# Cross attention rewritten, its memory work moved into the attention stage, and 16 residual tiles kept on the chip

## The chip, the cores and the metric

One Trainium2 chip, all 8 cores. Each core computes one row of the batch (4096 tokens) and none talks to another. The metric is the device time in microseconds of the slowest core. In the names of the traces PE is TensorE, DVE VectorE, ACT ScalarE, POOL GpSimd and SP SyncE; PEq, POOLq and so on are their queues.

## What is computed

A decoder layer: two kinds of attention on the normalised stream, a cross attention on 256 memory tokens, and a mixture of 32 experts of which each token takes two. The part that changes most is the second line of these three:

```python
x = x + jnp.concatenate([a_out, r_out], axis=-1) @ w_out[l]
x = x + memory_cross_attention(rms_norm(x, cross_norm_g[l]), rms_norm(mem, mem_norm_g[l]), ...)
x = x + hierarchical_moe(rms_norm(x, moe_norm_g[l]), ...)

def memory_cross_attention(h, m, w_q, w_kv, q_qk_g, k_qk_g, w_o):     # 4 heads of 256
    q = rms_norm((h @ w_q).reshape(B, S, CROSS_HEADS, CROSS_HEAD_DIM), q_qk_g)
    kv = m @ w_kv
    k = rms_norm(kv[..., :D_MODEL].reshape(B, M, CROSS_HEADS, CROSS_HEAD_DIM), k_qk_g)
    v = kv[..., D_MODEL:].reshape(B, M, CROSS_HEADS, CROSS_HEAD_DIM)
    s = jnp.einsum('bshd,bmhd->bhsm', q, k) * (CROSS_HEAD_DIM ** -0.5)
    p = jax.nn.softmax(s, axis=-1)
    return jnp.einsum('bhsm,bmhd->bshd', p, v).reshape(B, S, D_MODEL) @ w_o
```

The reference works in float32; the kernel multiplies in bfloat16 and routes in float32.

## The kernel before

The kernel is written by hand for the five engines, with a semaphore for each hand-over, and runs in stages; `join()` lets every engine wait for all others between them. Tokens go in 32 tiles of 128. The program writes each engine's instructions in one fixed order, from a Python list `order` that all engines of a stage share; an engine that waits holds back all that stands behind it in its queue. PSUM has eight banks, given out in that order (`B.use`).

- `tables()` and `phase_a()` (0 to 720 us of the trace): rotary tables, the input projection, the retention, and the attention's queries and keys. GpSimd also starts the conversion of the expert weights, 96 transfers that read 1 MB of float32 and write 0.5 MB of bfloat16 from DRAM to DRAM (`ewb_all`); 31 of them are in this stage.
- `phase_b()` (720 to 1348 us): causal attention in 8 blocks of four tiles, `attn(i)`. Block i has 4 heads times 4i+4 key tiles; TensorE makes scores (`qk`), ScalarE their exponentials `PTt`, TensorE the product with the values (`pv`), VectorE scales it to `a_b`. Beside block i run the four steps of each tile of block i-1, `outs`: load the retention rows `r_b` and the residual `x_t` (step 0), transpose (1, `aoT`), multiply with `w_out` (2 and 3), add, and store to `x1_d`. The generators take turns, one step each, so a block is some 17 rounds. The steps of `outs` all use bank 7. At each `out` step, and each fourth key tile, `pb_pool` issues one of the remaining 65 conversions; each waits for the last but one before it.
- `phase3()` (1348 to 2194 us): the weights are loaded through two staging tiles, scaled and rounded (`load_scaled`); the keys `KcT` and values `Vc` of the memory are made (`mem_*`); then a loop over the 32 tiles in 12 steps, 5 tiles at once, with the router's arithmetic (`experts`, `weights`, `places`) once in four tiles and the token lists written by GpSimd. The residual x2 is stored to `out_d`, the normalised rows to `hm_d`.
- `phase4()` and `phase5()` (2194 to 2758 us): lists, and the experts over gathered rows.
- `phase6()` (2758 us to the end): for each tile, load x2 from `out_d` and the two experts' rows from `y_d`, add with weights, store to `out_d`.

The changed functions follow with their line numbers:

Of the kernel before, what the change touches and what calls it, by code (L numbers as in the profile page):

```python
# [7 lines left out]
F32 = mybir.dt.float32  # L8
BF16 = mybir.dt.bfloat16
I32 = mybir.dt.int32  # L10
# [113 lines left out]
def build_program(S):  # L124
# [50 lines left out]
    with ExitStack() as es:  # L175
# [14 lines left out]
        def sb(name, shape, dt=F32, stack=es):  # L190
            return stack.enter_context(nc.sbuf_tensor("s_" + name, list(shape), dt))
# [5 lines left out]
        cst = sb("cst", [128, NCST])  # L197
# [3 lines left out]
        mask4 = sb("mask4", [128, 4, 128], F32)  # L201
# [4 lines left out]
        gq, gk = sb("gq", [128, 192]), sb("gk", [128, 192])  # L206
        pos_i, pos_f = sb("pos_i", [128, NT], I32), sb("pos_f", [128, NT])
# [597 lines left out]
        def phase_b():  # L805


            with ExitStack() as ps:
# [11 lines left out]
                stage = p2("stage2_", [128, 1024], F32, 4)  # L820
# [7 lines left out]
                for c in range(4):  # L828
                    sp.dma_start(out=stage[c][:], in_=w_out_d[:, 4 + c, :]).then_inc(*wr_ld[c].up(16))
# [9 lines left out]
                NR, NX1 = 4, 5  # L839
# [6 lines left out]

                def outs(tiles):
                    for t in tiles:
                        for st in range(4):
                            yield ("out", t, st)  # L850
                            yield None

# [12 lines left out]
                order = []  # L865
                for i in range(NB):
# [3 lines left out]
                    while gens:  # L870
                        for g in list(gens):
# [4 lines left out]
                            else:  # L876
                                gens.remove(g)
                order += [x for x in outs(range(NT - 4, NT)) if x]

                nth = {}  # L880
                for ev in order:
# [3 lines left out]
                    elif ev[0] == "pv":  # L885
                        _, i, h, j = ev
                        if j == 4 * i + 3:
                            for s in range(4):
                                B.use(("pv", i, h, s), s, s + 1)
                    elif ev[2]:  # L890
# [14 lines left out]
                def pb_sp():  # L905
                    for ev in order:
                        if ev[0] == "out" and ev[2] == 0:
# [7 lines left out]
                            if t == 0:  # L915
                                sp.wait_ge(*z_mk(1))
                                sp.dma_start(out=list_d.rearrange("(p n) o -> p (n o)", p=128), in_=none[:]).then_inc(*z_st.up(16))
                        elif ev[0] == "pv" and ev[2] == 3 and ev[3] == 4 * ev[1] + 3 and ev[1] + 2 < NB:
# [3 lines left out]
                    sp.wait_ge(*z_st.all())  # L922
# [15 lines left out]
                def pb_pe():  # L938
# [6 lines left out]
                    for ev in order:  # L945
# [14 lines left out]
                        elif ev[0] == "pv":  # L960
# [12 lines left out]
                            if j != 4 * i + 3:  # L973
                                mm.then_inc(*pvd.up())
                        else:
# [25 lines left out]
                def pb_act():  # L1001
                    for ev in order:
                        if ev[0] == "qk":
# [6 lines left out]
                            act.activation(out=PTt[m % 4][:, 0:n], in_=B[key][:, 0:n], func=AF.Exp, scale=rsk[:, j, h:h + 1]).then_inc(*B.empties(key))  # L1010
                        elif ev == ("out", 0, 0):
                            act.wait_ge(*w_ld.all())
                            for c in (1, 3):
                                act.wait_ge(*wr_ld[c].all())
                                act.activation(out=w_out[:, 4 + c, :], in_=stage[c][:], func=AF.Copy, scale=gn[:, c:c + 1]).then_inc(*wr_cast[c].up())
# [7 lines left out]
                def pb_dve():  # L1023
                    for ev in order:
                        if ev[0] == "pv":
# [15 lines left out]
                        elif ev == ("out", 0, 0):  # L1041
                            dve.wait_ge(*w_ld.all())
                            for c in (0, 2):
                                dve.wait_ge(*wr_ld[c].all())
                                dve.tensor_scalar(out=w_out[:, 4 + c, :], in0=stage[c][:], scalar1=gn[:, c:c + 1], scalar2=None, op0=ALU.mult).then_inc(*wr_cast[c].up())
# [23 lines left out]
        phase_a()  # L1069
        phase_b()  # L1070
        pkv.close()

        p36 = es.enter_context(ExitStack())
        lg_all = sb("lg_all", [128, NT, 36], F32, p36)
        w12 = sb("w12", [128, 2, NT], F32, p36)
        xidx, yidx, widx = (sb(n, [128, NTS], I32, p36) for n in ("xidx", "yidx", "widx"))
        runs, e_base = sb("runs", [128, 5, 32], F32, p36), sb("e_base", [128, 32], F32, p36)
        b_rt = sb("b_rt", [128, 36], F32, p36)

        def phase3():  # L1080


            with ExitStack() as ps:
                def p3(name, shape, dt=F32, n=None, stack=ps):
# [953 lines left out]
```

## Time and profile before

| | |
|---|---|
| median of 3 runs | 3096.6 us (2976.58 to 3177.27) |
| profiled execution | 2962.28 us |
| its span, slowest core (core 5) | 2960.5 us |
| spans of the 8 cores | 2851.6 to 2960.5 us |
| granted TensorE clock, mean | 0.848 to 0.856 |
| busy: TensorE, VectorE, ScalarE, GpSimd | 63%, 42%, 38%, 32% |

The profiled execution's own time is 1.8 us above its span. All times of the trace are from the start of that span, on the slowest core. Busy shares are means over stages that have different limits, so the stages have to be read one by one.

### The profile page before, as it was taken

The page shows a single profiled execution, that of the slowest core. Times are in us where ns is not written, and L with a number is a line of the kernel's source. Part 1 is how long each engine was busy: PE and PEld are TensorE (multiplying, and loading weights), DVE is VectorE, ACT ScalarE, POOL GpSimd, SP SyncE. Part 2 cuts the span into 40 slices and gives each one's busy share as a digit, 9 for nine tenths or more (in the row PEclk, how much of TensorE's full clock was granted, in tenths as well). Part 3 has the DMA queues.
Part 4 walks back from the last instruction along what each step waited for, and adds up shares of the span by engine and source line. Part 5 has one row for each costly group of instructions (what it writes and reads, how often), then busy time and mean ns, then how long its engine had stood idle before and what let it go on. Part 6 is the DMA issues. An engine that isn't in the chain of part 4 may idle for free.

```text
span 2960.5 us, 46282 instructions; the slowest of 8 cores (2851.6 to 2960.5 us)
## 1 busy us (share of the span) xinstructions
PE 1862.4 (63%) x12561; PEld 1055.0 (36%) x12561; DVE 1246.4 (42%) x3439; ACT 1132.3 (38%) x2439; POOL 948.9 (32%) x1064
## 2 busy tenths in 40 slices
PE   0377777775678898981287777687615777777100
PEld 0133333342445555640144454354412333333000
DVE  5266666665222111111266566566432333323234
ACT  0355656564345676750244343333201222222000
POOL 3166666664000000000023323332225555555000
PEclk9999999997889999995698888788757999989555
DMA  4644444443999996115311221221006775644699
GB/s 126 186 101 101 101 101 101 101 101 82 176 164 162 158 139 145 49 55 153 120 50 44 90 79 37 65 90 44 33 15 214 235 246 167 198 153 156 224 334 368
DMA packets 133349, 389.46 MB, mean 132 GB/s; under 512 B 31962, under 2 KB 57179, under 8 KB 123760
## 3 DMA queue, kind: packets, MB, share of 16 engines
q0 software_dynamic: 60128, 172.66, 26.1%
q1 hardware_dynamic: 59152, 163.51, 17.8%
q10 hardware_dynamic: 13824, 50.34, 4.2%
q8 instruction: 115, 1.88, 0.3%
q14 instruction: 130, 1.06, 0.1%
HBM read 446.13 MB, written 176.72 MB: 210 GB/s over the span
## 4 chain that ended last, share of the span: by engine, by line
PE 32%; DVE 18%; DMA 16%; issue 14%; ACT 7%; another core or an unknown queue 6%; POOL 5%; POOLq 1%; DVEq 1%; ACTq 1%; SPq 1%
PE bank L1862 4%; PE bank L969 4%; DMA s_r_b<-rout_s 4%; PE bank L998 4%; DMA s_y<-y_s 3%; PE bank L955 3%; PE bank L956 3%; PE bank L1422 3%; DMA out<-s_xo 2%; PE bank L1381 2%; PE bank L1877 2%; PE bank L423 2%; DVE s_qc_b L1593 1%; DMA s_wall<-ewb_all,s_widx 1%
## 5 line engine op out<-in xcount | busy, mean ns | idle before, releaser
L1010 ACT ACTIVATE s_PTt<-bank,s_rsk 128x512 bf16<-128x512 f32 (+1 forms) x576 | 354.9, 652 | 219.1 <-PE bank L956 103.0
L423 PE MATMUL bank<-s_w_all,s_xT 128*128 128x512 bf16 (+1 forms) x1280 | 315.1, 405 | 23.1 <-ACT s_xT L511 16.3
L969 PE MATMUL bank<-s_Vaug,s_PTt 128*128 128x129 bf16 x2112 | 223.8, 223 | 26.1 <-ACT s_PTt L1010 25.8
L955 PE MATMUL bank<-s_QT,s_KTn 128*128 128x512 bf16 (+1 forms) x576 | 213.4, 370 | 17.9 <-POOL s_KTo L834 17.9
L1862 PE MATMUL bank<-s_wall,s_XsT 128*128 128x512 bf16 x768 | 209.4, 421 | 21.2 <-DMA s_wall<-ewb_all,s_widx 12.4
L969 PEld LDWEIGHTS bank<-s_Vaug,s_PTt 128*128 128x128 bf16 x2112 | 165.4, 99 | 151.0 <-issue 48.5
L423 PEld LDWEIGHTS bank<-s_w_all,s_xT 128*128 128x128 bf16 x1280 | 129.4, 104 | 193.1 <-issue 83.7
L1381 PE MATMUL bank<-s_cw_q,s_hcT 128*128 128x512 bf16 x512 | 149.2, 455 | 23.9 <-DVE s_hcT L1577 17.1
L1915 DVE TENSOR_TENSOR s_act_b<-bank,s_sa 128x256 bf16<-128x256 f32 x96 | 40.8, 425 | 292.9 <-ACT s_sa L1894 245.8
L1820 POOL DMA_INDIRECT s_wall<-ewb_all,s_widx x96 | 95.2, 992 | 168.6 <-PE bank L1877 82.0
L1877 PE MATMUL bank<-s_wall,s_actT 128*128 128x512 bf16 x384 | 111.6, 418 | 43.6 <-ACT s_actT L1888 32.6
L1951 DVE SCALAR_TENSOR_TENSOR s_xo<-s_y,s_w,s_xo 128x1024 f32<-128x1024 f32 x64 | 82.2, 1284 | 122.8 <-DMA s_y<-y_s 119.0
L998 PE MATMUL bank<-s_w_out,s_aoT 128*128 128x512 bf16 x512 | 127.0, 393 | 8.6 <-DVE s_aoT L1053 4.3
L1422 PE MATMUL bank<-s_cw_o,s_ocT 128*128 128x512 bf16 x512 | 122.0, 393 | 16.2 <-ACT s_ocT L1322 16.1
L1059 DVE TENSOR_TENSOR s_x2t<-bank,s_x2t 128x512 f32<-128x512 f32 x64 | 44.3, 692 | 187.9 <-PE bank L998 184.1
L1053 DVE COPY s_aoT<-bank 128x1024 bf16<-128x1024 bf16 x32 | 22.1, 691 | 235.2 <-PE bank L986 235.2
L1894 ACT ACTIVATE s_sa<-bank 128x256 f32<-128x256 f32 x96 | 36.9, 384 | 214.7 <-PE bank L1862 122.8
L1862 PEld LDWEIGHTS bank<-s_wall,s_XsT 128*128 128x128 bf16 x768 | 74.3, 104 | 116.9 <-issue 60.4
L1301 ACT ACTIVATE s_qc_f<-bank,s_sm 128x512 f32<-128x512 f32 x64 | 41.6, 685 | 180.0 <-DVE s_qc_b L1593 151.4
L1835 POOL DMA_INDIRECT y_s<-s_yt,s_yidx x96 | 95.8, 998 | 44.3 <-issue 30.9
L956 PE MATMUL bank<-s_QT,s_KTr 128*128 128x512 bf16 (+2 forms) x288 | 108.1, 375 | 0.0
L1813 POOL DMA_INDIRECT s_xrow<-hm_s,s_xidx x96 | 98.2, 1023 | 26.9 <-issue 23.5
(341 smaller groups left out, 4192.9 us busy)
## 6 DMA issues: line engine op xcount, KB each, us to landing
s_y<-y_s SPq DMA_DIRECT2D x32, 1024.0 KB, 11.7
s_xt<-x SPq DMA_DIRECT2D x32, 512.0 KB, 5.1
ewb_all<-ew_g POOLq DMA_DIRECT2D x32, 512.0 KB
ewb_all<-ew_u POOLq DMA_DIRECT2D x32, 512.0 KB
ewb_all<-ew_d POOLq DMA_DIRECT2D x32, 512.0 KB
s_x2t<-x SPq DMA_DIRECT2D x32, 512.0 KB, 27.4
x_s<-s_x2t ACTq DMA_DIRECT2D x32, 512.0 KB, 9.3
s_x3t<-x_s SPq DMA_DIRECT2D x32, 512.0 KB, 3.7
```

Source lines behind the costliest of these rows:

```text
L423: mm = pe.matmul(B[key][:, 0:n], lhsT=xT[b][:, c, :], rhs=w_all[:, c, a:a + n], start=(c == 0), stop=(c == 7))
L955: pe.matmul(sv, lhsT=KTn[:, h, ks], rhs=q[:, r0:4, h, :], start=True, stop=False)
L956: mm = pe.matmul(sv, lhsT=(KTr, KTo)[h % 2][:, ks], rhs=q[:, r0:4, 4 + h // 2, :], start=False, stop=j < 4 * i)
L969: mm = pe.matmul(B[key][:, 0:129], lhsT=pt[:, (s - r0) * 128:(s - r0 + 1) * 128], rhs=Vaug[:, j, h, :], start=(j == 0), stop=(j == 4 * i + s))
L998: mm = pe.matmul(B[key][:], lhsT=aoT[b][:, c, :], rhs=w_out[:, c, hh * 512:(hh + 1) * 512], start=(c == 0), stop=(c == 7))
L1010: act.activation(out=PTt[m % 4][:, 0:n], in_=B[key][:, 0:n], func=AF.Exp, scale=rsk[:, j, h:h + 1]).then_inc(*B.empties(key))
L1381: mm = pe.matmul(B[key][:], lhsT=hcT[b][:, c, :], rhs=cw_q[:, c, hh * 512:(hh + 1) * 512], start=(c == 0), stop=(c == 7))
L1422: mm = pe.matmul(B[key][:], lhsT=ocT[b][:, c, :], rhs=cw_o[:, c, hh * 512:(hh + 1) * 512], start=(c == 0), stop=(c == 7))
L1813: pool.indirect_dma_start(out=xrow[n % NX][:], out_offset=None, in_=hm_d[:, :], in_offset=bass.IndirectOffsetOnAxis(ap=xidx[:, tile(n):til ...
L1835: pool.indirect_dma_start(out=y_d[:, :], out_offset=bass.IndirectOffsetOnAxis(ap=yidx[:, tile(n):tile(n) + 1], axis=0), in_=yt[n % NY][:], ...
L1862: mm = pe.matmul(B[key][:].rearrange("p (k f) -> p k f", k=2), lhsT=XsT[n % 3][:, c, :], rhs=wgu[:, :, c, :], start=(c == 0), stop=(c == 7))
L1877: mm = pe.matmul(B[key][:], lhsT=actT[n % 2][:, fc, :], rhs=wdv[:, fc, half * 512:(half + 1) * 512], start=(fc == 0), stop=(fc == 1))
```

## The change

1. In `phase_b` a third generator, `memory()`, takes turns with the other two from block 2 on. Its events make the memory's normalised rows, keys and values; the values are multiplied with the output weights at once (`VO`), so `cw_o` is used only there. Weights of keys and values come by GpSimd transfers that convert (`kv_in`), the query weights by SyncE. Staging and scratch tiles are reused, and `x_t` has 3 buffers, before 5.
2. `phase3` loses its preparation. Its loop is written in rounds, in each of which every engine does fixed steps of up to four tiles. The softmax's sums are a product with ones, their reciprocal is taken over 128x512, and the normalised probabilities `PTn` are multiplied with `VO`. Queries are squared by ScalarE and scaled straight from PSUM; the key gain holds the query gain too. The normalised input is loaded as bfloat16 by GpSimd from `x1_d`. Routing is in four pieces, one to a round.
3. x2 of tiles 0 to 15 stays in `xres` until `phase6`, which loads only the others. The expert rows have 5 buffers and wait for the sum instead of the store.

```diff
-                NR, NX1 = 4, 5
+                NR, NX1 = 4, 3
+                def memory():
+                    for mt in range(2):
+                        yield ("mem", "row", mt)
+                    for _ in range(12):
+                        yield None
+                    for mt in range(2):
+                        yield ("mem", "mT", mt)
+                        yield None
+                    for n in range(2):
+                        for mt in range(2):
+                            yield ("mem", "k", n, mt)
+                            for _ in range(3):
+                                yield None
+                            yield ("mem", "kT", n, mt)
+                            yield None
...
+                    if i >= 2:
+                        gens.append(side)
...
                 def pb_pool():
+                    def kv_in(n):
+                        if n >= 2:
+                            pool.wait_ge(*B.full(("mem", "k", n - 2, 1)))
...
+                        pool.dma_start(out=wkv[n % 2], in_=cw_kv_d[:, :, n * 512:(n + 1) * 512]).then_inc(*d_kv[n % 2].up(16))
                     for ev in order:
+                        if ev[:2] == ("mem", "row"):
+                            kv_in(ev[2])
+                            pool.wait_ge(*mms(ev[2] + 1))
+                            pool.tensor_tensor(out=msm[:, 2:3], in0=msm[:, 1:2], in1=mhalf[:, 0:1], op=ALU.pow).then_inc(*mrs.up())
+                        elif ev[:2] == ("mem", "k"):
+                            m = 2 * ev[2] + ev[3]
+                            pool.wait_ge(*kms(3 * m + 3))
...
+                            pool.tensor_tensor(out=msm[:, 8:10], in0=msm[:, 6:8], in1=mhalf[:, 0:2], op=ALU.pow).then_inc(*krs.up())
+                            if ev[3]:
+                                kv_in(2 + ev[2])
+                        elif ev == ("mem", "v", 3):
+                            pool.wait_ge(*B.full(ev))
+                            pool.dma_start(out=cw_o, in_=cw_o_d[:, :, :]).then_inc(*d_co.up(16))
                         if ev[0] == "out" or (ev[0] == "qk" and ev[3] % 4 == 3):
                             if cast < 96:
...
                 def pb_act():
+                        elif ev[:2] == ("mem", "row"):
+                            mt = ev[2]
+                            act.wait_ge(*d_m(16 * mt + 16))
...
+                            act.activation(out=m_b[mt], in_=m_f, func=AF.Square, accum_out=msm[:, 0:1]).then_inc(*msq.up())
+                            act.wait_ge(*msq.all())
+                            act.wait_ge(*mrs(mt + 1))
+                            act.activation(out=m_b[mt], in_=m_f, func=AF.Copy, scale=msm[:, 2:3]).then_inc(*mbr.up())
...
                 def pb_dve():
+                        elif ev[:2] == ("mem", "k"):
...
+                            dve.wait_ge(*krs(m + 1))
...
 (phase3)
+                PE_ROUND = (("q", 0), ("sum", 1), ("h", 2), ("o", 1), ("qT", 0), ("lg", 2), ("hc", -1), ("s", 0))
...
+                            dve.reciprocal(out=rden[:], in_=B[key][:].rearrange("p (h n) -> p h n", h=4)).then_inc(*B.empties(key))
...
+                            dve.tensor_tensor(out=PTn[t % 2][:], in0=PTc[t % 2][:], in1=rden[:].unsqueeze(2).broadcast_to([128, 4, 2, 128]), op=ALU.mult).then_inc(*pn.up())
...
+                        for lag, piece in ((3, groups), (4, experts), (5, weights), (6, places)):
+                            g = group(r, lag)
+                            if g is not None:
+                                piece(g)
...
 (phase6)
-                            sp.wait_ge(*d_out[b](16 * (t // NB6)))
-                        sp.dma_start(out=xo[b][:], in_=out_d[rows(t), :]).then_inc(*d_xo[b].up(16))
+                            sp.wait_ge(*sm(2 * (t - NB6) + 2))
...
+                        if KEEP <= n < NT:
```

GpSimd's queue in attention, where block 2's first round stands; before and after. `ewb_all<-` is a conversion, `s_stage_<-cw_kv` a load of key weights, `s_msm` holds the memory's mean squares and powers:

```order
463 L934 DMA ewb_all<-ew_g 128x2048
464 L934 DMA ewb_all<-ew_u 128x2048
465 L934 DMA ewb_all<-ew_d 128x2048
466 L934 DMA ewb_all<-ew_g 128x2048
467 L934 DMA ewb_all<-ew_u 128x2048
```

```order
463 L1023 DMA ewb_all<-ew_g 128x2048
464 L1023 DMA ewb_all<-ew_u 128x2048
465 L1023 DMA ewb_all<-ew_d 128x2048
466 L999 DMA s_stage_<-cw_kv 128x8x512
467 L1005 TENSOR_TENSOR s_msm<-s_msm,s_mhalf 128x1
468 L999 DMA s_stage_<-cw_kv 128x8x512
469 L1005 TENSOR_TENSOR s_msm<-s_msm,s_mhalf 128x1
470 L1023 DMA ewb_all<-ew_g 128x2048
```

Row 465 is the 29th conversion of the stage in both. After row 469 come 25 more, then the power for the first key block (row 495), 6, the second (502), 5, and the third (509).

VectorE's queue in the cross attention, some tiles into it. Before, the steps of several tiles follow on each other, with a reciprocal of one column for each head (`s_oc_b` is a head's result, `s_qc_b` the scaled query):

```order
1772 L1603 RECIPROCAL s_sm_2<-bank 128x1
1773 L1605 TENSOR_SCALAR s_oc_b<-bank,s_sm_2 128x256
1774 L1617 TENSOR_SCALAR s_sm_0<-s_sm_0 128x1
1775 L1622 SCALAR_TENSOR_TENSOR s_hm_f<-s_x3t,s_sm_0,s_mg 128x1024
1776 L1611 TENSOR_TENSOR s_x3t<-bank,s_x3t 128x512 x2
```

After, a whole round with the last row of the routing piece ahead of it:

```order
1756 L1619 TENSOR_TENSOR s_r_C_bf<-s_r_OH 128x128
1757 L1689 TENSOR_SCALAR s_sm_2<-s_sm_2 128x1
1758 L1696 TENSOR_SCALAR s_sm_4<-s_sm_4 128x1
1759 L1703 SCALAR_TENSOR_TENSOR s_hm_f<-s_xres,s_sm_2,s_mg 128x1024
1760 L1710 RECIPROCAL s_rden<-bank 128x512
1761 L1718 TENSOR_SCALAR s_sm_4<-s_sm_4 128x4
1762 L1724 TENSOR_TENSOR s_PTn<-s_PTc,s_rden 128x1024
1763 L1731 COPY s_hmT<-bank 128x512
1764 L1739 TENSOR_SCALAR s_qc_b<-bank,s_sm_4 128x256
1765 L1740 TENSOR_SCALAR s_qc_b<-bank,s_sm_4 128x256
1766 L1748 TENSOR_TENSOR s_xres<-bank,s_xres 128x512 x2
1767 L1755 COPY s_hcT<-bank 128x1024
```

The squares and the sum over them have left VectorE (to ScalarE), the four small reciprocals are one of 512 columns, and it stands between `hm_f` of one tile and the probabilities of the next.

## Rows read from the trace of the kernel before

**Rows 1.** Busy time of each engine by stage, core 5 (x: instructions).

```profile
720.00:1348.00 628.00, 523.44 (x4160) 314.49 (x4160) 130.25 (x356) 358.10 (x579) 40.91 (x71) 0.93 0.70 131
1013.80:1104.90 91.10, 79.91 (x667) 49.25 (x664) 15.46 (x45) 60.12 (x97) 8.05 (x16) 0.96 0.99 151
1353.00:1473.00 120.00, 20.36 (x96) 9.31 (x96) 20.60 (x32) 21.48 (x24) 8.35 (x13) 0.59 0.50 137
1473.00:2194.00 721.00, 494.63 (x3344) 318.73 (x3344) 406.16 (x1066) 257.63 (x432) 199.81 (x226) 0.83 0.18 59
2758.00:2960.50 202.50, 0.00 (x0) 0.00 (x0) 82.19 (x64) 0.00 (x0) 0.00 (x0) 0.50 0.94 332
```

**Rows 2.** TensorE's waits in attention: us in total, times, longest.

```profile
PE bank L984 <- DMA s_r_b<-rout_s: 53.1, 7, 12.9
```

**Rows 3.** Chain that ended last, 1348 to 1475 us: start, us, what.

```profile
1356.62 14.90 DMA s_stage<-cw_q
...
1472.96 3.17 DMA s_x3t<-x_s
```

**Rows 4.** GpSimd's conversions in attention, by time: start, us, engine and line.

```profile
795.12 0.52 POOL L934 DMA_DIRECT2D ewb_all<-ew_d  x1 [3.77 <-DMA ewb_all<-ew_g]
...
930.41 0.52 POOL L934 DMA_DIRECT2D ewb_all<-ew_d  x1 [4.60 <-DMA ewb_all<-ew_g]
...
1061.77 0.52 POOL L934 DMA_DIRECT2D ewb_all<-ew_d  x1 [4.43 <-DMA ewb_all<-ew_g]
...
1107.18 0.52 POOL L934 DMA_DIRECT2D ewb_all<-ew_d  x1 [3.91 <-DMA ewb_all<-ew_g]
...
1146.41 0.52 POOL L934 DMA_DIRECT2D ewb_all<-ew_d  x1 [5.39 <-DMA ewb_all<-ew_g]
```

**Rows 5.** SyncE's loads at the start of block 2, by time.

```profile
791.98 0.32 SPq L921 DMA_DIRECT2D s_QT<-q_s  x1
```

**Rows 6.** Loads of the residual in attention: KB each, us to landing (page, part 6).

```profile
s_x2t<-x SPq DMA_DIRECT2D x32, 512.0 KB, 27.4
```

**Rows 7.** VectorE in attention, by time: start, us, operation, idle before.

```profile
812.51 0.69 DVE L1053 COPY s_aoT<-bank 128x1024 bf16<-128x1024 bf16 x1 [16.59 <-PE bank L986]
...
855.98 0.69 DVE L1059 TENSOR_TENSOR s_x2t<-bank,s_x2t 128x512 f32<-128x512 f32 x1 [3.08 <-PE bank L998]
...
895.80 0.69 DVE L1053 COPY s_aoT<-bank 128x1024 bf16<-128x1024 bf16 x1 [4.96 <-PE bank L986]
```

**Rows 8.** TensorE in the cross attention, by time.

```profile
1646.16 1.87 PE L1436 MATMUL bank<-s_w_rt,s_hmT_f 128*128 128x36 f32 x16
...
1648.78 3.62 PE L1422 MATMUL bank<-s_cw_o,s_ocT 128*128 128x512 bf16 x16
1652.23 0.61 PE L1415 MATMUL bank<-s_ident_bf,s_oc_b 128*128 128x128 bf16 x8
...
1654.43 1.07 PE L1429 MATMUL bank<-s_ident_f,s_hm_f 128*128 128x128 f32 x8
```

**Rows 9.** GpSimd in the cross attention by line: busy, mean ns of one, idle before.

```profile
L1657 POOL TENSOR_TENSOR s_sm<-s_sm,s_mhalf 128x1 f32<-128x1 f32 x32 | 17.8, 556 | 156.1 <-DVE s_sm L1617 156.1
```

**Rows 10.** VectorE in the cross attention by line and shape.

```profile
L1622 DVE SCALAR_TENSOR_TENSOR s_hm_f<-s_x3t,s_sm,s_mg 128x1024 f32<-128x1024 f32 x32 | 41.1, 1285 | 32.1 <-POOL s_sm L1657 29.8 <-PE bank L1407 1.3 <-PE bank L1436 1.0
L1582 DVE TENSOR_TENSOR s_junk3d<-s_qc_f 128x1024 f32<-128x1024 f32 x32 | 39.0, 1220 | 0.3
...
L1577 DVE COPY s_hcT<-bank 128x1024 bf16<-128x1024 bf16 x32 | 22.0, 687 | 24.3 <-PE bank L1374 17.5 <-remote 6.8
...
L1603 DVE RECIPROCAL s_sm<-bank 128x1 f32<-128x1 f32 x128 | 20.3, 159 | 3.0 <-PE bank L1407 3.0
...
L1526 DVE RECIPROCAL s_r_den<-s_r_den 128x4 f32<-128x4 f32 x8 | 1.4, 178 | 0.8
```

**Rows 11.** Chain that ended last, 2150 to 2196 us.

```profile
2159.99 0.18 DVE s_r_gb L1463
...
2172.71 0.18 DVE s_r_pos_i L1555
```

More of the change, by code:

```diff
@@ L863, in attn @@
                     yield ("pv", i) + its[-1]
-                order = []
+                order, side = [], memory()
                 for i in range(NB):
@@ L877, in phase_b @@
                                 gens.remove(g)
+                order += [x for x in side if x]
                 order += [x for x in outs(range(NT - 4, NT)) if x]
@@ L1248, in phase3 @@
+                rcp, pn, ss2, ms2, rs2, hmf, hmb = (sigs.new(n) for n in ("recip", "p_normed", "x2_sq", "x2_ms", "x2_rstd", "hm_f", "hm_b"))
                 NG = 4
@@ new lines, in phase3, with at, group @@
+                R = range(-1, NT + 8)
+                def at(r, lag):
+                    return r - lag if 0 <= r - lag < NT else None
+                def group(r, lag):
+                    t = at(r, lag)
+                    return t // 4 if t is not None and t % 4 == 3 else None
+                PE_ROUND = (("q", 0), ("sum", 1), ("h", 2), ("o", 1), ("qT", 0), ("lg", 2), ("hc", -1), ("s", 0))
+                for r in R:
+                    for step, lag in PE_ROUND:
+                        t = at(r, lag)
+                        if t is not None:
+                            for k in range(2 if step in ("q", "h", "o", "s") else 1):
+                                B.use(("lg", t) if step == "lg" else (step, t, k))
+                    if group(r, 5) is not None:
+                        B.use(("cnt", group(r, 5)))
@@ new lines, in p3_sp @@
+                def p3_sp():
+                    for r in R:
+                        if r == -1:
+                            for n in range(3):
+                                sp.dma_start(out=X(n), in_=x1_d[rows(n), :]).then_inc(*d_x1[n].up(16))
+                        t = at(r, -3)
+                        if t is not None and t >= 3:
+                            b = t % NX
+                            if t >= NX:
+                                sp.wait_ge(*ss1(t - NX + 1))
+                            if t - NX >= KEEP:
+                                sp.wait_ge(*hmf(t - NX + 1))
+                                sp.wait_ge(*d_x2[b](16 * stored(t - NX)))
+                            sp.dma_start(out=X(t), in_=x1_d[rows(t), :]).then_inc(*d_x1[b].up(16))
@@ L1663, in p3_pool @@
                             pool.dma_start(out=hm_d[rows(t), :], in_=hm_b[b][:]).then_inc(*d_hm[b].up(16))
+                        for n in range(4):
+                            g = group(r, 7 + n)
+                            if g is not None and 4 * g + 3 < NT - 1:
+                                ids_out(g, n)
+                    for n in range(4):
+                        ids_out(NT // 4 - 1, n)
                     for s in d_hm + d_id:
```

900 lines of the change are left out of this document (477 added, 423 removed).

## Prediction, made before the changed kernel had run

> **What bounds the kernel now.** I read the busy time by stage first [rows 1]. Attention with the output projection takes 720 to 1348 us with TensorE busy 523 of 628; the memory's keys and values 120 us with TensorE busy 20; the cross attention with the router 721 us with TensorE busy 495; the last stage 202 us with the DMA engines 94% busy. The other stages keep their code, so four terms make the sum. Who waits ends last in each: in attention TensorE itself, apart from 53.1 us of waits for the retention rows [rows 2]; in the memory stage a chain of loads into two staging tiles, beginning at 1356.62 and ending at 1472.96 with the first tile's load [rows 3]; in the cross attention TensorE and VectorE by turns; in the last stage the transfers. Then I read GpSimd's queue during attention, which no wait on the page names as a cost. It converts 65 blocks of expert weights. Each issue waits for the one two places before it, and nothing else, so the queue goes at the pace of the transfers: the 8th is issued at 795.12, the 29th at 930.41, the 65th at 1146.41 [rows 4]. Attention's block 2 begins at 792 [rows 5]. GpSimd is thus 21 conversions behind the other engines, in program order, and today nobody waits for it.
>
> **Part 1, the memory's work goes into attention.** In the new order GpSimd's first small operation for the memory stands behind 29 conversions, and ScalarE's matching instructions stand in the first round of block 2. ScalarE squares memory row block 0 and then waits for that power. Behind it in its queue are the exponentials, so TensorE has nothing to multiply, and VectorE runs dry. From 1061.77 to 1107.18 nine conversions took 5.05 us each; that is my price with little other traffic, while 795.12 to 1146.41 gives 6.2 us for the mean of 57 [rows 4]. Twenty-one at 5.05, with some 5 us for the loads issued at 792, put the 29th at 906. Then the second row block is loaded (3.2 us is such a load with nothing in its way [rows 3], 27.4 the residual's in this stage [rows 6]; I take 10, since it is alone behind two transfers), squared and scaled, some 5 us: ScalarE goes on at about 921. Before, TensorE went on at about 812, because a retention tile was late (the copy at 812.51) [rows 7]. **First wait: 109 us.**
>
> VectorE comes to the first key block where before it added tile 7's first half, at 855.98 [rows 7], so now at 972, with 7 us for the new matmuls. There it waits for a power behind 25 more conversions. From 920, 24 of them at 5.05 (121), with 14 us for loads, stores and the rest of the two key blocks' weights, end at 1055. VectorE also evicts attention's results, so TensorE stops with it. The second key block wants 6 more conversions (about 1094), the third 5 more and a weight load (about 1124). The third one's place is where tile 9 was copied before, at 895.80 [rows 7]. **At that point attention is 228 us late.**
>
> After it all conversions are done. The later blocks no longer meet retention rows behind conversions: three waits of the 53.1 us, **−23**. The rest of the memory's work is TensorE's: 16 matmuls of 512 columns take 3.6 us [rows 8], so the last key block (8 matmuls), value projections (64 of 256 columns) and 32 matmuls with the output weights give about 17 us with the transposes; 21 events take turns with the output projection on one bank, and three in four wait one 0.7 us eviction with its hand-over, some 15; the output weights (four times a conversion's read, so 20 us, less one round of 4) are issued just before they are wanted, 16; gaining the query weights about 3. **+51.** With three x tiles in place of five the loads start later, which costs at most some us at block 1 and is hidden after. Attention grows by 228 − 23 + 51 = **256 us**. If conversions alone were bound by their read of 1 MB at the 332 GB/s of the last stage [rows 1], 3 us each, 57 of them give back 115: 141 us. At 6.2 us each they add 66: 322.
>
> **Part 2, the memory stage goes.** From 1350 to 1473 stand 16 + 8 staged loads and two serial passes [rows 3]; small loads of 2 us remain. **−121.**
>
> **Part 3, the cross attention.** Each tile loses the product with the values and the transposes behind it; the probabilities are normalised first and multiplied with the values already run through the output weights. TensorE's work at full clock is: queries and output 3.6 each, router 1.87, three sets of transposes 0.61, 0.61 and 1.07, scores 1.05, column sums 0.45 [rows 8]: 13 us. But VectorE runs in one fixed order per round, and a cycle goes through it: copy 0.69, a routing piece, mean square 0.3, power on GpSimd 0.56 [rows 9] with its hand-overs 0.9, hm_f 1.29, reciprocal of 128x512, scale 0.18, product of 1024 elements 1.22 [rows 10], then TensorE's output 3.5, transposes 0.61, router 1.87, transposes 0.61, and the copy again. The routing pieces took from 2159.99 to 2172.71 for four, so 3.2 us each [rows 11], one in each round. Eight hand-overs at 0.12 add 1. Without the reciprocal that is 15.4 us.
>
> **The wide reciprocal** has no row. From below it is bounded by an ordinary operation that moves as many bytes from PSUM, the copy's 0.69 us; from above by the slope between one column (159 ns) and four (178 ns), 6.3 ns for a column [rows 10], so 3.4 us. The one row of several columns is that of four, and it is nearest in kind: I take 3.4. The cycle is 18.8 us. TensorE will idle a third of the round, and in this stage it had a granted clock of 0.83, a mean of the levels 1.2 and 2.4 GHz [rows 1]; a slower clock on its 6.6 us of the cycle adds 1. **19.8 us for a tile**, where before it was (721 − 44)/32 = 21.2. The stage is 32 × 19.8 = 634, with 10 for the first loads, 22 for the last two rounds and 34 from the last logits, 2159.99 [rows 11], to the end of the stage: 700. **−21** (19 to 21.5 us a tile: −47 to +33).
>
> The Trainium skill (VectorE: DVE Perf Modes, "First, the fixed hardware budget") describes the reciprocal as an iterative divide with a repeat count of 8. By that rule an estimate would be eight times the running part of a 128x512 operation, 4.4 us, and the total 32 us longer than mine; the 19 ns between one and four columns fit less than eight passes and more than one.
>
> **Part 4, the last stage.** It moves 67 MB at 332 GB/s [rows 1]. Sixteen loads of 0.5 MB go, one in eight: **−25**, for which the loads must follow on each other as closely as now. The y tiles now wait for VectorE's sum and no longer for a store, which can give some 10 more. Sixteen stores less in the cross attention cost and gain nothing there: its DMA share was 0.18 [rows 1]. The experts' stage is untouched.
>
> **The sum:** 256 − 121 − 21 − 25 = +89 us on the profiled execution's 2962.3, so **3051 us**. The median of the three runs shown is 134 us above that execution; if as many runs after are disturbed, the median moves alike.
>
> **Rivals.**
> *The reciprocal runs at one element a step.* The four-column row is noise of the fixed cost: another of four columns would cost no more than an add of four, about 163. Then the cycle is 16.1, with the clock 16.8, the stage 604, and part 3 gives −117: 256 − 121 − 117 − 25 = −7, **2955 us**, not slower. It decides once the operation is under about 2 us; above that each microsecond costs 32. For it: no row shows a VectorE operation of many columns above 1.3 ns for one. Against it: four columns cost more than one.
> *GpSimd catches up faster.* If, with all else stopped, a conversion takes 3 us, 115 us come back: **2936 us**, and with the cheap reciprocal 2840, clearly faster. Against it: the DMA share is already 0.99 in the stretch from 1014 to 1105 [rows 1], of which my 5.05 us come.
> *The stop is worse*, with 6.2 us a conversion: +66, **3117 us**.
> *The change doesn't do what it says*: the 16 rows stay, but the stage isn't shorter, because y lands no sooner: +25 on any of these.
>
> **How the numbers follow.** The forecast case has 0.5 (2990 to 3100 by itself), the cheap reciprocal 0.24, fast conversions 0.1, the worse stop 0.13, anything else 0.03. A measurement of this kernel tells a change from none from about 2%, 59 us. Slower: most of the forecast case and the worse stop, 0.57. Within 2%: the rest of it, most of the cheap reciprocal and half of the fast conversions, 0.32. Faster: 0.11. The range runs from 2925, which leaves out the fast ends, to 3150.
>
> **What would show it.** In the profile after: ScalarE waits for one GpSimd power of about 110 us near 800, VectorE for another of 60 to 100 us near 1000, and attention ends near 1604. The cross attention follows within 5 us, takes some 700, and VectorE's 128x512 reciprocal is 3.4 us. The last stage is near 175. The forecast is wrong if the attention stage grows by less than 150 us, or if a tile of the cross attention takes under 18 us.

## The result, and the profile after

| | before | after |
|---|---|---|
| median of 4 runs | 3043.99 us (2976.58 to 3177.27) | 3122.95 us (3107.22 to 3165.62) |
| ratio, 95% interval | | 1.0448 [1.0346, 1.055] |
| profiled execution | 2962.28 us | 3127.6 us |

The changed kernel is slower by 4.5%. Forecast was +89 us on the profiled execution; measured are +165. In many executions of this program the cores of one die end 1 to 12% later than the others, at a lower clock or with a longer expert stage; the comparisons leave these out, and where an experiment's profile fell into one, its stages are read on a core of the other die.

By stage, of the slowest core of each kernel (core 5 before, core 0 after); the first row begins at 723.7 us in both, and the memory stage of before is counted in it:

| stage | before, us | after, us | measured | forecast |
|---|---|---|---|---|
| attention and memory | 749.4 | 896.1 | +147 | 256 − 121 = +135 |
| cross attention | 728.8 | 702.2 | −27 | −21 |
| lists and experts | 562.9 | 556.1 | −7 | 0 |
| last stage | 195.7 | 247.9 | +52 | −25 |

A core of the faster die (core 0 before, core 4 after) gives +126, −20, +10 and +48, so the same picture. Of the 76 us that the forecast lacks, the last stage holds 77.

The busy time of each engine by stage, after, core 0, to be read beside [rows 1] (columns: stretch, its length, PE, PEld, DVE, ACT, POOL busy, granted clock, DMA share, GB/s). The last two rows are the last stage, up to the sum of tile 16 and from there:

```profile
723.70:1619.80 896.10, 551.57 (x4320) 326.65 (x4320) 160.81 (x421) 365.84 (x589) 48.65 (x82) 0.83 0.57 105
1619.80:2322.00 702.20, 472.99 (x2896) 268.46 (x2896) 378.21 (x747) 250.95 (x632) 213.90 (x226) 0.81 0.23 62
2322.00:2878.10 556.10, 377.33 (x2113) 183.00 (x2113) 177.05 (x324) 127.48 (x289) 301.39 (x300) 0.86 0.55 188
2878.10:2972.90 94.80, 0.00 (x0) 0.00 (x0) 43.65 (x34) 0.00 (x0) 0.00 (x0) 0.50 0.94 304
2972.90:3125.90 153.00, 0.00 (x0) 0.00 (x0) 38.52 (x30) 0.00 (x0) 0.00 (x0) 0.50 0.51 195
```

TensorE's busy time in attention and memory is 551.57 us of 896; before it was 523 + 20 in the two stages of [rows 1]. So all but some 8 us of the growth is idle time. The last stage falls apart: the sums of 17 tiles in 95 us at a DMA share of 0.94, then those of 15 in 153 us at 0.51.

The queue of GpSimd, by time, to be read beside [rows 4]:

```profile
786.98 0.52 POOL L1023 DMA_DIRECT2D ewb_all<-ew_d  x1 [6.81 <-DMA ewb_all<-ew_g]
...
905.60 0.52 POOL L1023 DMA_DIRECT2D ewb_all<-ew_d  x1 [3.75 <-DMA ewb_all<-ew_g]
906.30 0.91 POOL L999 DMA_DIRECT2D s_stage_<-cw_kv  x1 [0.19 <-issue]
907.23 0.60 POOL L1005 TENSOR_TENSOR s_msm<-s_msm,s_mhalf 128x1 f32<-128x1 f32 x1
...
923.78 0.58 POOL L1005 TENSOR_TENSOR s_msm<-s_msm,s_mhalf 128x1 f32<-128x1 f32 x1 [15.09 <-DVE s_msm L1177]
```

ScalarE in the same stretch, by time (L1147 squares a memory row block, L1150 scales it, L1141 is attention's exponential):

```profile
821.94 1.84 ACT L1141 ACTIVATE s_PTt<-bank,s_rsk 128x512 bf16<-128x512 f32 x3 [3.06 <-DVE s_x2t L1254]
846.22 1.06 ACT L1147 ACTIVATE s_cw_q<-s_none 128x1024 bf16<-128x1024 f32 x1 [22.44 <-DMA s_none<-mem]
...
907.92 1.15 ACT L1150 ACTIVATE s_cw_q<-s_none,s_msm 128x1024 bf16<-128x1024 f32 x1 [60.55 <-POOL s_msm L1005]
922.15 1.06 ACT L1147 ACTIVATE s_cw_q<-s_none 128x1024 bf16<-128x1024 f32 x1 [13.09 <-DMA s_none<-mem]
...
925.51 1.82 ACT L1141 ACTIVATE s_PTt<-bank,s_rsk 128x512 bf16<-128x512 f32 x3
```

From 823.8 to 925.5 there is no exponential. The first power runs at 907.23, behind the 29th conversion at 905.60, which is the place that the prediction gave it (906). The waits of the whole stage, 724 to 1620 us, core 0 (us in total, times, longest), to be read beside [rows 2]:

```profile
PE bank L1058 <- ACT s_PTt L1141: 226.2, 28, 101.0
ACT s_PTt L1141 <- DVE s_x2t L1254: 197.6, 22, 98.0
...
DVE s_cw_q L1201 <- POOL s_msm L1011: 131.1, 4, 94.4
```

The first stop is TensorE's 101.0 us; the second is VectorE's 94.4 us for GpSimd's power of the first key block, on which ScalarE then waits (98.0).

The cross attention's rows on the page (line, engine, operation, shapes, count, busy, mean ns of one, idle before):

```profile
L1409 PE MATMUL bank<-s_VO,s_PTn 128*128 128x512 bf16 x512 | 185.4, 541 | 117.3 <-DVE s_PTn L1724 117.3
...
L1797 POOL TENSOR_TENSOR s_sm<-s_sm,s_mhalf 128x4 f32<-128x4 f32 x32 | 59.7, 1866 | 175.3 <-DVE s_sm L1718 175.3
L1710 DVE RECIPROCAL s_rden<-bank 128x512 f32<-128x512 f32 x32 | 107.3, 3352 | 14.3 <-PE bank L1393 14.3
```

The reciprocal took 3352 ns against the 3.4 us taken from the slope in [rows 10]. Tiles follow each other every 19.3 us (from `PTn` of tile 0 to that of tile 31, 1653.6 to 2252.6), where 19.8 was forecast. TensorE waits 117.3 us for VectorE's normalised probabilities, which stand behind it.

The Trainium skill's account (VectorE: DVE Perf Modes, "First, the fixed hardware budget") of an iterative divide with a repeat count of 8 gave an estimate of 4.4 us; the measured 3.35 us decides.

The last stage of a core of the other die, core 4, and SyncE's queue in it on core 0, by time:

```profile
2790.80:3040.60 249.80, 0.00 (x0) 0.00 (x0) 82.17 (x64) 0.00 (x0) 0.00 (x0) 0.50 0.67 235
```

```profile
2972.98 0.33 SPq L2101 DMA_DIRECT2D s_xo<-out  x1
2973.41 0.39 SPq L2095 DMA_DIRECT2D s_y<-y_s  x1
2984.55 0.33 SPq L2101 DMA_DIRECT2D s_xo<-out  x1
2984.98 0.39 SPq L2095 DMA_DIRECT2D s_y<-y_s  x1
```

There too the stage takes 250 us at a share of 0.67. On core 0 there is one y load per 11.5 us, always right behind the load of an x2 tile. That load (L2101) is for the tile four places ahead, and waits for the store of the tile four places before its own, which is the tile just summed; the next y load stands behind it in one queue. So load, sum and store of successive tiles follow each other instead of overlapping. The same queue before, core 5, some tiles into the stage:

```profile
2803.43 0.33 SPq L1942 DMA_DIRECT2D s_xo<-out  x1
2803.80 0.61 SPq L1943 DMA_DIRECT2D s_y<-y_s  x1
2809.44 0.33 SPq L1942 DMA_DIRECT2D s_xo<-out  x1
2809.82 0.86 SPq L1943 DMA_DIRECT2D s_y<-y_s  x1
```

There the x2 load and the y load of one tile were issued together, every 6 us, and both stood behind a wait for the store of the tile four places before. So the wait for a store is not new. What is new is that x2 is loaded four tiles ahead of y: the y load now stands behind the store of the tile just before it.

### The profile page after: what moved, and what is told of

Same layout as the page of the kernel before. It is cut to its first block, busy times and chain, and to the rows that moved or that the text cites. A ratio compares the mean times of both kernels' runs of the same rounds, so it can differ in the third digit from the quotient of the medians.

```text
span 3125.9 us, 45435 instructions; the slowest of 8 cores (3025.6 to 3125.9 us)
## 1 busy us (share of the span) xinstructions
PE 1848.4 (59%) x12177; PEld 1011.4 (32%) x12177; DVE 1230.5 (39%) x3152; ACT 1112.3 (36%) x2625; POOL 960.5 (31%) x1060
## 4 chain that ended last, share of the span: by engine, by line
PE 35%; DMA 25%; DVE 15%; issue 12%; ACT 5%; another core or an unknown queue 4%; POOL 3%; POOLq 1%; DVEq 1%; ACTq 0%; SPq 0%
PE bank L1409 6%; DMA ewb_all<-ew_u 5%; DMA s_y<-y_s 5%; PE bank L2011 4%; DMA ewb_all<-ew_g 3%; PE bank L1385 3%; PE bank L1058 3%; DMA ewb_all<-ew_d 3%; PE bank L1129 3%; PE bank L1044 3%; PE bank L1045 3%; DMA s_wall<-ewb_all,s_widx 3%; PE bank L2026 2%; DVE s_rden L1710 2%
## 5 line engine op out<-in xcount | busy, mean ns | idle before, releaser
L1141 ACT ACTIVATE s_PTt<-bank,s_rsk 128x512 bf16<-128x512 f32 (+1 forms) x576 | 354.1, 651 | 373.3 <-DVE s_x2t L1254 197.6
L424 PE MATMUL bank<-s_w_all,s_xT 128*128 128x512 bf16 (+1 forms) x1280 | 313.6, 403 | 22.4 <-ACT s_xT L512 16.0
L1409 PE MATMUL bank<-s_VO,s_PTn 128*128 128x512 bf16 x512 | 185.4, 541 | 117.3 <-DVE s_PTn L1724 117.3
L1409 PEld LDWEIGHTS bank<-s_VO,s_PTn 128*128 128x128 bf16 x512 | 64.2, 130 | 230.7 <-issue 218.3
L1385 PE MATMUL bank<-s_cw_q,s_hcT 128*128 128x512 bf16 x512 | 118.4, 385 | 5.0 <-issue 3.6
L1797 POOL TENSOR_TENSOR s_sm<-s_sm,s_mhalf 128x4 f32<-128x4 f32 x32 | 59.7, 1866 | 175.3 <-DVE s_sm L1718 175.3
L1710 DVE RECIPROCAL s_rden<-bank 128x512 f32<-128x512 f32 x32 | 107.3, 3352 | 14.3 <-PE bank L1393 14.3
```

The lines of the kernel that those rows point to most:

```text
L424: mm = pe.matmul(B[key][:, 0:n], lhsT=xT[b][:, c, :], rhs=w_all[:, c, a:a + n], start=(c == 0), stop=(c == 7))
L1385: mm = pe.matmul(B[key][:], lhsT=hcT[t % 2][:, c, :], rhs=cw_q[:, c, hh * 512:(hh + 1) * 512], start=(c == 0), stop=(c == 7))
L1409: mm = pe.matmul(B[key][:], lhsT=PTn[t % 2][:, j // 2, j % 2, :], rhs=VO[:, j, hh * 512:(hh + 1) * 512], start=(j == 0), stop=(j == 7))
L1710: dve.reciprocal(out=rden[:], in_=B[key][:].rearrange("p (h n) -> p h n", h=4)).then_inc(*B.empties(key))
```

## The experiments

Every edit is on the changed kernel, but for one on the kernel before. "Faster die" is the median span of the four cores of the die that ended first, the middle one over all runs: 3037 us for the changed kernel, 2895 for the kernel before (33 runs on three chips).

**16 output tiles in the last stage.**

```diff
-                NB6, NO = 5, 4
+                NB6, NO = 5, 16
```

> The changed kernel with 16 buffers for the residual tiles of the last stage in place of 4, so that no load of x2 waits for a store. Queue theory: in the changed kernel SyncE's queue stands at the wait for tile t's store before it may issue the load of y for tile t+1, so from tile 16 on the stage is one tile after the other, 11.4 us each. Without that wait the stage goes at the pace of its first half or of the transfers, 5 to 6 us a tile: about 175 to 185 us in place of 255, the whole 70 to 80 us shorter, near 3050. Rival, transfers: loads of x2 and stores share the DMA engines with y in the second half and that alone makes it slow; then the stage stays within 15 us of 255.

The cross attention and the last stage of core 0:

```profile
1618.20:2316.90 698.70, 466.58 (x2864) 268.74 (x2896) 378.23 (x747) 251.25 (x632) 214.13 (x227) 0.81 0.24 62
...
2796.60:2973.50 176.90, 0.00 (x0) 0.00 (x0) 82.19 (x64) 0.00 (x0) 0.00 (x0) 0.50 0.97 332
```

176.9 us at 332 GB/s, in the last stage, and 173 to 182 on the die's four cores; faster die 2976, 61 less. That is near the 175 of the prediction. The edit changes both a count and a wait, so one more run parts them.

**The x2 loads of the last stage from GpSimd's queue, with 4 tiles.**

```diff
...
-                        n = t + NO
-                        if KEEP <= n < NT:
-                            if n - NO >= KEEP:
-                                sp.wait_ge(*d_out[n % NO](16 * ((n - KEEP) // NO)))
-                            sp.dma_start(out=xo[n % NO][:], in_=out_d[rows(n), :]).then_inc(*d_xo[n % NO].up(16))
+                def p6_pool():
+                    for t in range(NT):
+                        n = t + NO
+                        if KEEP <= n < NT:
+                            if n - NO >= KEEP:
+                                pool.wait_ge(*d_out[n % NO](16 * ((n - KEEP) // NO)))
+                            pool.dma_start(out=xo[n % NO][:], in_=out_d[rows(n), :]).then_inc(*d_xo[n % NO].up(16))
...
+                p6_pool()
```

> The changed kernel with its 4 output tiles, but in the last stage the loads of x2 for tiles 16 to 31, with their waits for the stores, are issued from GpSimd instead of SP. Theory (the y loads stood in SP's queue behind the load of x2 that waits for a store; the count of output tiles is not the matter): the last stage falls from about 250 us to 175 to 195, as with 16 output tiles. Rival (4 output tiles are too few: the sum waits for the x2 tile wherever its load stands): y loads run ahead by at most five tiles and the stage stays above 230.

The last stage of core 7, the slowest:

```profile
2863.90:3045.10 181.20, 0.00 (x0) 0.00 (x0) 82.19 (x64) 0.00 (x0) 8.55 (x16) 0.50 0.97 324
```

181.2 us with the same four tiles and the same waits. The cost was the place of the wait in the queue of the y loads, not the number of tiles. (The x2 loads also go by another DMA queue here; the run before this one leaves them on SyncE's and comes to the same time.) Faster die 2978.

**The conversions in step with the scores.** One conversion is issued per eighth score step, where before one stood at every fourth score step of a block row and at every output projection.

```diff
...
-                        if ev[0] == "out" or (ev[0] == "qk" and ev[3] % 4 == 3):
-                            if cast < 96:
+                        if ev[0] == "qk":
+                            nqk += 1
+                            if nqk % 8 == 0 and cast < 96:
```

> The changed kernel, but GpSimd issues one conversion at every 8th score step of attention (65 over the first 520 of 576) in place of one at each output step and each fourth key tile. Nothing else moves. Queue theory: GpSimd is then abreast of the other engines when the memory's small operations come; the waits of 60 and 94 us vanish and the attention stage is 628 us plus the memory's own work of 50 to 75, less up to 50 of waits for retention rows: 640 to 700 in place of 896, the whole 200 to 250 us shorter, near 2890. Rival, work: the stage is long because of the memory's matmuls, the turns on bank 7 and the three x tiles; then it stays above 850.

Attention with memory on core 0, and three of its waits there:

```profile
724.10:1448.80 724.70, 549.57 (x4269) 330.69 (x4320) 161.22 (x421) 366.38 (x589) 48.88 (x82) 0.91 0.70 130
```

```profile
PE bank L1059 <- ACT s_PTt L1142: 80.4, 30, 22.3
...
ACT s_cw_q L1156 <- DMA s_stage_<-cw_q: 41.0, 4, 22.3
...
PE bank L1105 <- DMA s_stage_<-cw_o: 18.6, 1, 18.6
```

Attention with the memory's work takes 725 us in place of 896. The longest stop of TensorE for an exponential is 22.3 us, no longer 101.0, and VectorE's and ScalarE's waits for a power are gone from the list. So the order of GpSimd's queue was worth 171 us. The expectation of 640 to 700 was missed. Faster die 2888.

Where the rest lies shows when the same point is looked up in three traces: VectorE's copy `aoT` for tile 11, behind the memory's key blocks, and for tile 31, the last. Before (core 5), after (core 0) and this run (core 0):

```profile
926.13 0.69 DVE L1053 COPY s_aoT<-bank 128x1024 bf16<-128x1024 bf16 x1 [5.05 <-PE bank L986]
...
1337.57 0.69 DVE L1053 COPY s_aoT<-bank 128x1024 bf16<-128x1024 bf16 x1 [0.86 <-PE bank L986]
```

```profile
1170.18 0.69 DVE L1248 COPY s_aoT<-bank 128x1024 bf16<-128x1024 bf16 x1 [2.32 <-PE bank L1117]
...
1610.31 0.69 DVE L1248 COPY s_aoT<-bank 128x1024 bf16<-128x1024 bf16 x1 [0.86 <-PE bank L1117]
```

```profile
956.69 0.69 DVE L1249 COPY s_aoT<-bank 128x1024 bf16<-128x1024 bf16 x1 [2.32 <-PE bank L1118]
...
1436.72 0.69 DVE L1249 COPY s_aoT<-bank 128x1024 bf16<-128x1024 bf16 x1 [0.86 <-PE bank L1118]
```

The changed kernel is 244 us late at tile 11 and 273 at tile 31. This run is 31 late at tile 11 and 99 at tile 31. So the queue makes 213 of the 244, and after tile 11 this run loses 68 us where the changed kernel loses 29. There its conversions still run (the last is issued at 1255.27; the changed kernel's were all issued by 1139), and the query weights come late: ScalarE waits 41.0 us for them, in the changed kernel 12.1:

```profile
ACT s_cw_q L1155 <- DMA s_stage_<-cw_q: 12.1, 1, 12.1
```

That the conversions are what delays these loads is read from the two traces and wasn't tried by itself.

**The same edit on the kernel before.** The diff is the same.

> The kernel before with only that same edit: one conversion at every 8th score step. It prices what the edit gives without the memory's work. Queue theory: nobody waits for GpSimd there, so at most the 53 us of waits for retention rows come back: attention 580 to 628, the whole 0 to 50 us shorter. If it gave 200 us, the edit would be something else than a cure of the change's waits.

Ratio to the kernel before 0.9986 [0.9922, 1.005]. Attention and memory of core 0:

```profile
727.00:1472.60 745.60, 539.10 (x4213) 323.29 (x4256) 150.39 (x388) 379.56 (x603) 51.85 (x87) 0.88 0.70 133
```

It is within 8 us of before (749 on core 5, 753 on core 0). The rearrangement is worth next to nothing in itself; it is worth 171 us once another engine waits for something behind those conversions.

**A copy in place of the reciprocal.** It leaves out the reciprocal of the softmax sums, so the probabilities are scaled wrongly.

```diff
-                            dve.reciprocal(out=rden[:], in_=B[key][:].rearrange("p (h n) -> p h n", h=4)).then_inc(*B.empties(key))
+                            dve.tensor_copy(out=rden[:], in_=B[key][:].rearrange("p (h n) -> p h n", h=4)).then_inc(*B.empties(key))
```

> The changed kernel with a copy in place of the 128x512 reciprocal of the softmax sums; so it leaves the reciprocal out and multiplies by the sums, and what follows is computed on other numbers (the routing too, so the experts' stage may differ). Cycle theory: the reciprocal of 3.35 us is on the cycle through VectorE, so each tile of the cross attention is 2.7 us shorter, and the stage some 85 us shorter, near 605. Rival: another engine or a wait ends the round; then it is less than 30 us shorter.

The cross attention of core 0, and the copy's row there:

```profile
1602.50:2177.80 575.30, 420.69 (x2864) 257.59 (x2896) 296.05 (x747) 251.26 (x632) 210.50 (x227) 0.89 0.31 75
```

```profile
L1710 DVE COPY s_rden<-bank 128x512 f32<-128x512 f32 x32 | 21.9, 686 | 14.1 <-PE bank L1393 14.1
```

VectorE lost 2.67 us per tile (3352 − 686 ns), the stage 4.0 us per tile (702.2 − 575.3 over 32). The cycle of the prediction runs through VectorE indeed, and more comes back than the operation took: the granted clock rises from 0.81 to 0.89, and TensorE's busy time falls to 421 us from the 467 us that the run with 16 output tiles shows for the same stage, with as many records. These 46 us are about the size of what comes back beyond the operation (1.3 us per tile, 42 in all); how much of them lies on the cycle isn't shown. Faster die 2899.

**The reciprocal on ScalarE as exp(−ln(sum)).**

```diff
...
-                            dve.reciprocal(out=rden[:], in_=B[key][:].rearrange("p (h n) -> p h n", h=4)).then_inc(*B.empties(key))
+                            act.activation(out=flat(rden), in_=B[key][:], func=AF.Ln).then_inc(*rcp.up())
+                            act.wait_ge(*rcp.all())
+                            act.activation(out=flat(rden), in_=flat(rden), func=AF.Exp, scale=-1.0).then_inc(*B.empties(key))
```

> The changed kernel with the reciprocal of the softmax sums made on ScalarE as exp(-ln(sum)), two 128x512 activations per tile, in place of VectorE's 3.35 us. Theory (the cross attention's cycle runs through VectorE, and each microsecond taken from it comes back once or more per tile): the stage falls from 700 us to 560 to 620, as with the copy in its place. Rival 1 (the delay is in the chain scores, sum, reciprocal, product and not in VectorE's total): the two activations, some 1.2 us together plus a handover, give the same gain less about 1 us per tile, 590 to 650. Rival 2 (each change between the functions costs ScalarE a table load): two or more loads per tile show, and the stage stays above 650.

The cross attention of core 4, and ScalarE's two new groups there:

```profile
1614.40:2213.40 599.00, 438.08 (x2896) 260.17 (x2896) 274.67 (x715) 283.95 (x696) 203.35 (x226) 0.87 0.28 72
```

```profile
L1516 ACT ACTIVATE s_rden<-s_rden 128x512 f32<-128x512 f32 x32 | 20.2, 630 | 2.9
L1514 ACT ACTIVATE s_rden<-bank 128x512 f32<-128x512 f32 x32 | 18.8, 589 | 0.9 <-PE bank L1393 0.9
```

599 us, against 703 on the same core of the changed kernel, and no idle time before the two activations that would point to a table load for each. Both the theory's range and that of its first rival hold 599, so the run doesn't part them. The four cores of the faster die end at 2921 to 2941 us, 106 less in the median than after the change. The kernel's one time, 3114.16 us, doesn't show it: two cores of the other die took 638 and 668 us for lists and experts, where the faster die took 479 to 486. Whether the edit has a part in that, one run can't say.

**Conversions in step and 16 output tiles together.**

> The changed kernel with two edits together: GpSimd's conversions issued one per eighth score step of the attention (instead of at the mask positions and the output projections) and 16 output tiles instead of 4 in the last stage. Theory (the lateness of the attention comes from GpSimd's in-order queue, and the last stage's from the load that waits for a store): the two gains lie in different stages and add, about 170 us from the attention and about 76 from the last stage; attention and memory about 725 us, last stage 173 to 182, the cross attention unchanged near 700, and a ratio to the kernel before of 0.96 to 0.98. Rival (the transfers that no longer wait collide somewhere else, in the expert rounds between): the stage between the lists and the first y load gets longer than 560 us and eats half of the sum.

Core 4, attention with memory and the last stage:

```profile
727.60:1459.80 732.20, 552.55 (x4320) 328.89 (x4320) 161.06 (x421) 366.35 (x589) 49.20 (x83) 0.90 0.69 129
...
2636.10:2817.30 181.20, 0.00 (x0) 0.00 (x0) 82.19 (x64) 0.00 (x0) 0.00 (x0) 0.50 0.97 324
```

Median of 4 runs 2890.73 us; ratio to the kernel before 0.9696 [0.9593, 0.98], so it is faster, by 2 to 4%. Faster die 2817, 220 less than after the change: 149 and 61 from the single edits make 210. The rival, that the expert stage would eat the gain, falls: that stage is 476 us on this core, and 547 on the slowest, core 3 (from 2164.3 to the first y load at 2711.3), where the slowest core took 556 after the change and 563 before.

**All three edits, run twice.**

> The changed kernel with all three edits: conversions in step with the score steps, 16 output tiles in the last stage, the reciprocal on ScalarE as exp(-ln(sum)). Theory (three separate causes in three separate stages): the gains add, 170 + 76 + 80 to 130 us; a ratio to the kernel before of 0.92 to 0.95. Rival (with a shorter cross attention the tail of the conversions or the weights of the experts is late instead): the expert rounds start late or are longer by what the stages before saved, and the ratio stays above 0.96.

> The kernel with all three edits again, for a ratio with an interval. Theory: three gains that add, 0.93 to 0.96 of the kernel before and 0.88 to 0.92 of the changed kernel. Rival (the hundred microseconds that ScalarE's reciprocal saves per core are lost again by the slowest core in the expert rounds): the same ratio as with the first two edits alone, 0.97.

Core 0 of the second of them:

```profile
723.80:1452.70 728.90, 543.71 (x4269) 328.69 (x4320) 161.22 (x421) 366.58 (x589) 48.76 (x83) 0.91 0.70 130
1452.70:2070.90 618.20, 433.43 (x2864) 261.03 (x2896) 274.54 (x715) 284.24 (x696) 203.44 (x227) 0.85 0.28 70
...
2556.40:2736.30 179.90, 0.00 (x0) 0.00 (x0) 82.18 (x64) 0.00 (x0) 0.00 (x0) 0.50 0.98 327
```

Faster die 2725 and 2727 us in the two, 0.94 of the kernel before and 0.90 of the changed one; the single gains, 149 + 61 + 106 = 316, add to the measured 311. Three causes, three stages. The medians of the slowest core, 2883.44 and 2867.97 us, lie higher; the shortest three of the ten runs took 2834.51, 2818.09 and 2780.58, against 2946.95 to 2995.53 of the kernel before beside them. No interval comes of three, so that this kernel is faster than the one with two edits is shown for the faster die (by 91 us) and not for the slowest core. The one with two edits is faster than both kernels.

## Why the prediction was right and where it was wrong

As a change from the profiled execution, the direction held and the measured time lies in the range. The size did not: +89 forecast, +165 measured on the profiled execution, 4.5% by the ratio where 3.0% was forecast. The predicted 3051 us stands on the profiled execution of 2962.3, and so it lies 46 us below the median of 3096.6 that was shown ahead, while the changed kernel's median came out at 3122.95. It is 5 us below its profiled execution, where before the median shown ahead was 134 us above.

**The step that failed is part 4**, the last stage at −25, "for which the loads must follow on each other as closely as now". They do not. The prediction saw that the y tiles now wait for VectorE's sum, and took that as good for some 10 us more. It didn't follow the wait that was left in the queue, that of the x2 load for a store: with x2 loaded four tiles ahead, this is the store of the tile just summed, and the next y load is queued behind it on SyncE. Measured +52. Both ways of taking the wait out of the y loads' path give 173 to 182 us, near the forecast's 175.

**Part 1** forecast +256, with the memory stage's −121 making +135; measured +147. The mechanism is as told, and its parts have the forecast sizes. The first power runs behind the 29th conversion, at 907.23 for 906, and the first `aoT` copy of block 2 comes at 927.87 for 812.51, 115 us late for the 109. VectorE's second stop is 94.4 us, within 60 to 100, and its power comes at 1070.75 for 1055; the third key block, which the prediction placed where tile 9 was copied before (895.80), comes at 1139.92, 244 us late for the 228. Tile 11, just behind the key blocks, is also 244 late, and what follows adds 29 for the −23 + 51 = 28. The place forecast for the second key block, 1094, is 9 us more than the six conversions from 1055 come to, a term that the prediction doesn't name.

Some sizes inside were off. ScalarE's wait for the first power is 60.5 us, not about 110: 22.4 us before it go to the first memory row block, which I had put at nothing. They lie within the same stop and cost nothing beyond it, as the power's time is set by the conversions. The load of the second row block took 13.1, for which I took 10. The retention rows' waits fell from 53.1 to 15.0 us, 38 for the 23. And the 228 us are not all given back when the queue is put right: the conversions in step gave 171, since that run loses 68 us after tile 11 in place of 29. So the 100 us that it stays above before are not the price of the memory's work alone. Its TensorE waits for exponentials hold 55 more than before,

```profile
PE bank L969 <- ACT s_PTt L1010: 25.8, 31, 1.1
```

80.4 against 25.8, and 45.2 of the 80.4 lie after tile 11, where the changed kernel has 18.9.

**Parts 2 and 3.** The memory stage's own time went. The cross attention was forecast at 700 and took 702, with a shorter tile (19.3 for 19.8 us) and some 19 us more at the two ends; the reciprocal at 3.4 us took 3.35, and the cheap reciprocal, a rival at 0.24, falls by that row. What was off is the price of a microsecond: the cheap-reciprocal rival gave back 3.0 us of a tile for a reciprocal 2.7 us shorter, and in the run with the copy 2.67 us less give 4.0. With the rival's cheap reciprocal the stage would have been 575, not 604.

**The rivals.** Conversions that catch up faster with all else stopped: from 828.24 to 905.60, with TensorE and VectorE idle, fifteen took 5.16 us each, close to my 5.05 and far from the 3 of the rival; the six before them, beside running attention, took 6.9. "The stage isn't shorter", at +25, has the right stage and a third of the size.

## What to carry to other kernels

For each wait that a change adds to a queue, or that stays while the entries around it move, list what is issued behind it on that queue, and ask what each of those entries waited for before; a wait costs by its followers, not by itself. A queue that nobody waits for can be far behind without showing in any profile; before putting a small operation on it, compare the program order with the times at which its entries are issued. And an experiment that takes out one cause can bring in another: look up the same instruction in the traces of before, after and the experiment, and see at which point each is late.

## What the runs showed of the hardware

- The reciprocal of 128x512 fp32 from PSUM took 3352 ns on VectorE, 4.9 times the copy of the same shape (686 ns); on ScalarE the logarithm took 589 ns and the exponential 630.
- GpSimd's power of 128x4 took 1866 ns in the cross attention, where that of 128x1 took 556 ns before [rows 9]; in the changed kernel's `phase_a` one of 128x4 took 1.00 to 1.03 us (602 to 720 us, core 0).
- The converting transfers from DRAM to DRAM keep the DMA engines busy at a low rate: with the other engines idle, a share of 0.99 at 109 GB/s, where the last stage of before had 0.94 at 332 [rows 1]. The changed kernel, core 0:

```profile
850.00:906.00 56.00, 0.00 (x0) 0.00 (x0) 0.00 (x0) 0.00 (x0) 6.07 (x12) 0.50 0.99 109
```

- With the copy in the reciprocal's place TensorE idled less, and its granted clock rose in the cross attention from 0.81 to 0.89 (levels 1.2 and 2.4 GHz). The stage was 123 us shorter than in the run with 16 output tiles (575.3 against 698.7), and TensorE's own busy time in it 46 us less.
- Taking a transfer's wait out of a shared queue brought the DMA share of the last stage from 0.67 (core 4 after) to 0.97, with the same tiles and the same waits.
